# Expert weights in 16 KB runs per partition, with the model and expert channels dealt to partitions in a new order

**Profiler page.** One profiled execution on the slowest core, in us unless ns is written; L12 is line 12 of the kernel. 1 busy time (PEld: TensorE's weight loads), 2 busy tenths in 40 slices (PEclk: granted clock), 3 DMA queues, 4 the chain that ended last, 5 costly groups with the idle time before them and its releaser, 6 DMA issues.

```text
span 1357.7 us, 14459 instructions
## 1 busy us (share of the span) xinstructions
PE 1238.1 (91%) x5818; PEld 626.0 (46%) x5818; DVE 348.7 (26%) x683; ACT 157.8 (12%) x292; POOL 29.9 (2%) x60
## 2 busy tenths in 40 slices
PE   8999989999999998989888898988889898988988
PEld 7688687558553342433433243333424243433423
DVE  2656673221143030220303032120303022120303
ACT  3243311012210010000000010000001000000001
POOL 4000030000000000000000000000000000000000
PEclk9999999999979999999999999999999998999989
DMA  7313420261929999999999999999999999999995
GB/s 243 137 63 124 147 102 1 62 263 48 361 77 354 419 414 417 418 415 421 413 423 414 419 416 417 419 415 421 414 420 415 418 418 415 420 414 422 414 417 210
DMA packets 95987, 442.61 MB, mean 326 GB/s; under 512 B 11824, under 2 KB 11824, under 8 KB 63184
## 3 DMA queue, kind: packets, MB, share of 16 engines
q1 hardware_dynamic: 92400, 442.04, 81.0%
q10 hardware_dynamic: 3552, 0.08, 0.1%
HBM read 441.06 MB, written 1.05 MB: 326 GB/s over the span
## 4 chain that ended last, share of the span: by engine, by line
PE 64%; DMA 29%; ACT 2%; DVE 1%; issue 1%; SPq 1%; ACTq 0%; DVEq 0%
PE ps L1841 16%; DMA ring<-in_w_gate_up_dram 15%; PE ps L1798 13%; DMA kvx<-in_w_gate_up_dram 13%; PE ps L1297 9%; PE ps L1750 4%; PE ps L1757 4%; PE ps L1304 4%; PE ps L1538 2%; PE ps L1589 2%; DMA kvx<-in_w_down_dram 2%; ACT work L810 1%; SPq L441 1%; PE ps L1503 1%; PE ps L1514 1%
## 5 line engine op out<-in xcount | busy, mean ns | idle before, releaser
L1798 PE MATMUL ps<-ring,work 128*64 128x512 f32 x1536 | 358.8, 622 | 59.7 <-DMA ring<-in_w_gate_up_dram 59.7
L1798 PEld LDWEIGHTS ps<-ring,work 128*64 128x64 f32 x1536 | 116.9, 143 | 300.7 <-issue 266.5
L1841 PE MATMUL ps<-ring,work 128*64 128x512 f32 x768 | 170.1, 595 | 15.2 <-ACT work L810 15.2
L1231 DVE TENSOR_SCALAR work<-ps 128x512 f32<-128x512 f32 x32 | 22.1, 692 | 612.4 <-PE ps L1798 612.4
L1798 PE MATMUL ps<-early,work 128*64 128x512 f32 x256 | 114.5, 601 | 21.9 <-DMA kvx<-in_w_gate_up_dram 21.9
L1798 PE MATMUL ps<-kvx,work 128*64 128x512 f32 x256 | 114.8, 602 | 0.0
L1841 PEld LDWEIGHTS ps<-ring,work 128*64 128x64 f32 x768 | 59.1, 137 | 109.8 <-issue 98.9
L1297 PE MATMUL ps<-hT,ring 128*128 128x256 f32 x416 | 92.7, 384 | 1.5 <-DVE hT L866 1.5
L807 ACT ACTIVATE work<-work 128x512 f32<-128x512 f32 x32 | 20.2, 630 | 573.4 <-DVE work L1231 573.4
L1297 PEld LDWEIGHTS ps<-hT,ring 128*128 128x128 f32 x416 | 79.9, 193 | 13.6 <-issue 2.7
L1798 PEld LDWEIGHTS ps<-early,work 128*64 128x64 f32 x256 | 34.4, 138 | 94.6 <-issue 94.6
(11 more groups left out here) (297 smaller groups left out, 1053.1 us busy)
## 6 DMA issues: line engine op xcount, KB each, us to landing
ring<-in_w_gate_up_dram SPq DMA_DIRECT2D x96, 2048.0 KB, 24.7
ring<-in_w_down_dram SPq DMA_DIRECT2D x48, 2048.0 KB, 26.6
early<-in_w_gate_up_dram SPq DMA_DIRECT2D x16, 2048.0 KB, 24.8
kvx<-in_w_gate_up_dram SPq DMA_DIRECT2D x16, 2048.0 KB, 27.7
early<-in_w_down_dram SPq DMA_DIRECT2D x8, 2048.0 KB, 27.9
kvx<-in_w_down_dram SPq DMA_DIRECT2D x8, 2048.0 KB, 23.7
ring<-in_w_in_dram SPq DMA_DIRECT2D x7, 2048.0 KB, 8.5
ring<-in_w_xkv_dram SPq DMA_DIRECT2D x4, 2048.0 KB, 10.1
```

Source lines behind the costliest of these rows:

```text
L1231: V.tensor_scalar(gS[:, a, :], ps[a][:, :], LIMIT, None, ALU.min).then_inc(j_g, 1)
L1798: ins = M.matmul(ps[b][r, :], hgT[:, k, r], w[a][:, kk, WIDE * b:WIDE * b + WIDE], start=False, stop=(k == KD - 1))
L1841: ins = M.matmul(ps[4 + b][r, :], actT[:, k, r], w[a][:, kk, WIDE * b:WIDE * b + WIDE], start=(k == 0), stop=(k == KF - 1))
```

**Starting point.**

- median of 3 runs: 1361.92 us (1358.46 to 1364.01)
- profiled execution: 1359.5 us, span 1357.7 us
- TensorE matmul (PE) busy: 1238.1 us, 91% of the span
- VectorE (DVE) / ScalarE (ACT) busy: 348.7 us / 157.8 us
- mean granted TensorE clock: 0.974
- bytes moved by DMA: 442.61 MB, mean 326 GB/s, 95987 packets
- packets under 8 KB / under 2 KB: 63184 / 11824
- chain that ended last: PE 64%, DMA 29%, ACT 2%, DVE 1%

**Reference program.**

```python
def moe_ffn(h, w_router, b_router, w_gate_up, b_gate_up, w_down, b_down):
    ht = h.reshape(B * T, D)                     # 256 x 1024, h = rms_norm(x, moe_norm)
    logits = (ht @ w_router) + b_router          # 1024 x 32
    ...                                          # top 4, softmax -> combine (256 x 32)
    for e in range(N_EXPERTS):
        gu = ht @ w_gate_up[e] + b_gate_up[e]    # 1024 x 2048
        gate = jnp.minimum(gu[:, :D_EXPERT], SWIGLU_LIMIT)
        up = jnp.clip(gu[:, D_EXPERT:], -SWIGLU_LIMIT, SWIGLU_LIMIT)
        act = (up + 1.0) * (gate * jax.nn.sigmoid(SWIGLU_ALPHA * gate))
        y = y + combine[:, e:e + 1] * (act @ w_down[e] + b_down[e])   # 1024 x 1024
```

**Patch.** Each fill still reads the same 2 MB of HBM. Within it, partition p now gets neighbouring rows: rows 256q + 2p and 256q + 2p + 1 of gate/up, rows 512q + 4p to 512q + 4p + 3 of down. The contraction channels on partitions must be in the same order, so the router weights and the norm's gain are loaded in it, the normalised rows are written with their columns permuted, and the activation's transposes read every fourth column.

```diff
-        gu_v = w_gate_up[0].rearrange("e (k p) n -> e p k n", p=P)
-        dn_v = w_down[0].rearrange("e (k p) n -> e p k n", p=P)
+        gu_v = w_gate_up[0].rearrange("e (q p k) n -> e q p k n", p=P, k=2)
+        dn_v = w_down[0].rearrange("e (q p k) n -> e q p k n", p=P, k=4)
...
-                    src = view[bass.ds(e, 1), :, nk * q:nk * q + nk, :].rearrange("e p k n -> p (e k) n")
+                    src = view[bass.ds(e, 1), q, :, :, :].rearrange("e p k n -> p (e k) n")
                 sp.dma_start(slot(s).rearrange("p (k n) -> p k n", k=nk), src).then_inc(landed[s], 16)
...
-            load(wr[:, :, :], w_router[0].rearrange("(k p) n -> p k n", p=P))
+            load(wr[:, :, :].rearrange("p (q k) n -> p q k n", k=2), w_router[0].rearrange("(q p k) n -> p q k n", p=P, k=2))
...
-            load(gains[:, 3, :], moe_norm[0].rearrange("(k p) -> p k", p=P), s_par)
+            load(gains[:, 3, :].rearrange("p (q k) -> p q k", k=2), moe_norm[0].rearrange("(q p k) -> p q k", p=P, k=2), s_par)
...
-                    V.tensor_scalar(dst[:, tb, :], src[:, tb, :], r, None, ALU.mult).then_inc(s_hn, 1)
+                    d, s = dst[:, tb, :], src[:, tb, :]
+                    if pairs:
+                        d = d.rearrange("p (q k d) -> p q k d", q=4, k=2)
+                        s = s.rearrange("p (q d k) -> p q k d", q=4, k=2)
+                    V.tensor_scalar(d, s, r, None, ALU.mult).then_inc(s_hn, 1)
...
-            norm_rows(xs, hn, 4, [0])
+            norm_rows(xs, hn, 4, [0], pairs=True)
...
-                        ins = M.transpose(ps[a][:, P * k:P * k + P], aS[:, a, P * k:P * k + P], ident[:, :])
+                        ins = M.transpose(ps[a][:, P * k:P * k + P], aS[:, a, :].rearrange("p (d k) -> p k d", k=4)[:, k, :],
+                                          ident[:, :])
```

More of the change, by code:

```diff
@@ L437, in expert_fill @@
                 if isinstance(e, int):
-                    src = view[e, :, nk * q:nk * q + nk, :]
+                    src = view[e, q, :, :, :]
                 else:
-                    src = view[bass.ds(e, 1), :, nk * q:nk * q + nk, :].rearrange("e p k n -> p (e k) n")
+                    src = view[bass.ds(e, 1), q, :, :, :].rearrange("e p k n -> p (e k) n")
                 sp.dma_start(slot(s).rearrange("p (k n) -> p k n", k=nk), src).then_inc(landed[s], 16)
@@ L851, in root_wait, with norm_rows @@
                 dve.wait_ge(s_root, rooted[0])
-            def norm_rows(src, dst, cols, blocks=range(TB)):
+            def norm_rows(src, dst, cols, blocks=range(TB), pairs=False):
                 for tb in blocks:
@@ L1134, in _ @@
             residual("xo", range(3))
-            norm_rows(xs, hn, 4, [0])
+            norm_rows(xs, hn, 4, [0], pairs=True)
             turned("h3T", hT, 3, range(2))
             residual("xo", [3])
-            norm_rows(xs, hn, 4, [1])
+            norm_rows(xs, hn, 4, [1], pairs=True)
             turned("h3T", hT, 3, range(2, 4))
```

**Predicted.** The prediction took the weight stream to bound the expert loop: 1.5 to 1.6 us less a pair over 15.2 pairs saves 23 to 24 us, against at most 1.5 us once for strided reads, giving 1340 us, range 1326 to 1362.

**Outcome.** Change in run time: -1.6%.

The changed kernel takes 1339.47 us (median; 1336.58 to 1340.94) against 1361.31 us for the kernel before on the same chip: ratio 0.9837, 95% interval 0.981 to 0.9865, 21.8 us faster. The profiled execution has a span of 1336.7 us, 21.0 us less than before.

What follows compares the result with a forecast made beforehand.

Steps and rivals of the forecast that it cites:

- The stream binds, not TensorE: Expert-pair loop: the weight stream sets the pace, DMA share 1.02; TensorE works 58.47 of 70 us, 50.5 us of a pair.
- waits of more than 28 us for a gate/up fill: Chain of waits in the expert loop: each pair waits more than 28 us for a gate/up fill, two such 60.49 us apart.
- The price of a run: Weight fills: each run costs 9.0 ns on top of 150.8 ns per 4 KB, so 16 KB runs stream at 428 GB/s.
- The saving of a pair: Expert loop: a pair's fills take 58.8 us after, instead of 39.8 plus 20.5 us, 1.5 to 1.6 us less.
- The time of the kernel: Whole kernel: 15.2 pairs of saturated stream save 23 to 24 us; 1340 us predicted, chance of faster 0.74.
- The strided reads: Normalised rows and activation transposes: even doubled, 1.5 us once and 0.9 us a pair in TensorE's slack.
- The way in which it could have failed: Weight stream: engines collide in memory, 410 GB/s, 61.4 us a pair, kernel about 1378 us; no chance of its own given.
- The milder miss: Weight stream: nothing gained over 8 KB runs, only down fills gain 0.6 us a pair, about 9 us; no own chance given.

**Why the prediction was right, and which terms were off.**

**The main cause.** The expert stage is paced by the weight stream, whose DMA engines are busy all the time, and each run (one unbroken piece of memory for one partition) costs them a fixed time of about 8 ns beside its bytes. The change cut the runs from 65536 to 24576 for the same 402.7 MB; 40960 runs less at 8 ns, shared by 16 engines, are an estimate of 20.5 us. The stream went from 417 to 428 GB/s between 470 and 1280 us, a pair of experts from 60.49 to 59.07 us, and the kernel from 1361.3 to 1339.5 us. The number that shows it: with each partition's 16 KB at the same addresses but cut into four runs of 4 KB, the kernel took 1370.98 us, and cut into two of 8 KB, 1348.34 us.

**The stream binds, not TensorE: right.** The prediction read this from a DMA share of 1.02 next to a TensorE that was busy for 58.47 of 70 us. TensorE's total busy time stayed at 1238 us, and 20.8 of the 21.0 us of span came out of its idle time. Its work per pair was read too low, though: the 70 us stretch isn't a whole number of pairs and gave 50.5 us; it was also the lowest of nine such stretches, whose mean is 62.00 of 70 us. Between 470 and 1280 us TensorE was busy for 717.06 of 810 us before and 732.54 after, 53.5 us of 60.49 and 53.4 of 59.07. The forecast had 3 us more slack than there was, and it did not matter at 59 us a pair. It also spoke of waits of more than 28 us for a gate/up fill. Those are times from issue to landing; TensorE stood still for at most 3.1 us at a time, 79.2 us in all between 470 and 1280 us before and 60.9 after.

**The price of a run: right, about 1 ns high.** Two rates inside one pair, 422 GB/s with 8 KB runs and 410 with 4 KB runs, gave 150.8 ns for 4 KB of bytes and 9.0 ns for the run, and from that 428 GB/s for 16 KB. Whole stretches with a single run length now give, for one of 16 engines: 4 KB at 412 GB/s = 159.1 ns, 8 KB at 423 = 309.9 ns, 16 KB at 428 = 612.5 ns. The steps are 150.8 ns for 4 KB more and 302.6 ns for 8 KB more, which is a straight line with 7 to 8 ns left over for the run itself. The pair lengths of these three kernels, 61.42, 59.68 and 59.07 us with 6144, 3072 and 1536 runs, give 9.1 ns and 6.4 ns for the two steps and 8.2 ns over both. With 8.2 ns the kernels of mixed run lengths come to 60.38, 59.59 and 59.85 us a pair; 60.49, 59.56 and 59.77 were measured. So the price is known to within about 2 ns, and what is left for the addresses in these kernels is not above 0.2 us a pair. The Trainium skill, "DMA: Bandwidth & Descriptors", section "Where 436 GB/s comes from", puts a fabric ceiling of 435.2 GB/s on the 16 ports; the slope measured here, 4 KB in 150.8 to 151.3 ns, corresponds to 433 to 435 GB/s, which agrees. That section of the Trainium skill also says that between HBM and SBUF a limit of about 358 GB/s per core binds; the 428 GB/s measured here on one core lie above it, and the measurement decides. The same page's section "Why small descriptors are slow (HBM only)" in the Trainium skill names a fixed cost of about 3 cycles per packet, at the fabric's 850 MHz an estimate of 3.5 ns, and 32 bytes of descriptor, at the 27 GB/s of one engine here an estimate of 1.2 ns; the 7 to 8 ns measured here are more than both together.

**The saving of a pair: right in kind, a little high.** 1.5 to 1.6 us was forecast, 1.42 us measured. The surplus is rounding in the subtraction: a pair has 2560 runs less, which at the forecast's own 9.0 ns and 16 engines is 1.44 us. With the down weights alone in long runs a pair took 0.93 us less, with the gate/up weights alone 0.72 us less, where about 0.9 and 0.6 us were expected. The two exceed the 1.42 us of both together by 0.2 us. That is no more than the scatter: executions of one kernel differ by 3 to 7 us, which would be 0.2 to 0.4 us a pair, and the stream's own rate adds up, from 417 to 424 and 421 GB/s with one half each and to 428 with both.

**The time of the kernel: close in part by luck.** The forecast took 23 to 24 us off 1361.9 us and allowed 1.5 us once for normalised rows read with a stride; counted together that gives 1339.4 to 1340.4 us. At 1.44 us a pair its 15.2 pairs would have given 21.9 us, and the 1.5 us did not come. The two misses had opposite signs, and the stated 1340 us lies 0.5 us from the result. In the profiled executions the stretch from that normalisation to the end became 22.8 us shorter, which is 16 pairs at 1.42 us. It began 1.75 us later (386.07 us against 384.32), which is not the change's doing: with the same change and 8 KB runs it began at 384.5 us.

**The strided reads cost next to nothing: right, and less than allowed for.** The forecast allowed 1.5 us once for the normalised rows and 0.9 us a pair for transposes that read every fourth column. The row instruction took 0.77 us before and after; the four transposes took 0.49 to 0.50 us instead of 0.45 us, in time that TensorE has to spare.

**The way in which it could have failed did not come.** The fear was that long runs of neighbouring partitions make the engines collide in memory, with the stream back at 410 GB/s and about 1378 us. The stream ran at 428 GB/s. The milder miss, a stream that gains nothing above 8 KB, is refuted too: with everything in 8 KB runs the kernel takes 8.9 us more than with 16 KB runs.

**What to carry to other kernels.**

When the DMA share is 1.0 and transfers of different run lengths follow each other, their two rates in the profile give the price of a run and of a byte, and from them the rate of a longer run (here 428 GB/s forecast for 16 KB and 428 measured); here 7 to 8 ns a run, worth 2.7% of the stream from 4 KB to 8 KB and 1.2% more from 8 KB to 16 KB. The order of a contraction is free, so rows can be dealt to partitions such that each partition's share of a fill is one run, if both operands of every matmul use the same order. The gain arrives in full only while the stream is the limit: TensorE's work of a pair is now 53.4 of 59.07 us (732.54 of 810 us busy), so a further saving of more than 5 us a pair would meet it, by this estimate.

**What the runs showed that was not expected.**

- **Short runs hold up the queue that issues them.** The instruction that issues a fill took 0.33 to 0.43 us throughout when all runs were 16 KB; with 4 KB runs for down it took far longer. Between 470 and 1280 us, kernel before (ns min/median/max):

```profile
L441 SPq DMA_DIRECT2D ring<-in_w_down_dram x40: 372/2508/7957, 516.2 to 1256.9; - x40
...
L441 SPq DMA_DIRECT2D early<-in_w_down_dram x7: 409/9098/9137, 470.7 to 1188.2; - x7
```

  Kernel after:

```profile
L441 SPq DMA_DIRECT2D ring<-in_w_down_dram x40: 332/333/333, 517.6 to 1230.7; - x40
...
L441 SPq DMA_DIRECT2D early<-in_w_down_dram x7: 328/333/333, 472.1 to 1171.1; - x7
```

  With 4 KB runs everywhere most issues took 4 to 5 us, about what one fill takes to stream. From 751 to 781 us they took 4.68 to 4.88 us each with 0.2 us between them. So the issuing queue itself is a rival for what sets the rate. The other runs speak against it. With only the down weights in 16 KB runs the ring's down issues took 0.33 to 0.35 us and its gate/up issues 0.37 us in the median, and the gate/up stretches still ran at 421 GB/s. With 8 KB runs everywhere the ring's issues took 0.54 us in the median, and the step to 16 KB runs still gained 8.9 us. The 4 KB rate lies on the straight line through the other two, and the DMA engines were fully busy in it (share 1.03). What a request behind such a long issue would lose was not measured.
- **Time from issue to landing is no measure of speed here.** Its median over the same stretch rose from 25.7 to 27.3 us while the stream got faster, and with 4 KB runs everywhere, in the slowest kernel, it was 23.5 us. The likely reason, not tested by itself, is that issues which don't stall come earlier, so a fill waits longer behind the others.
- **A stride did not slow VectorE.** The normalisation of 128x1024 float32 took 754 ns with its input read at every second element, as it did with neighbouring ones. The strided transposes on TensorE went from 273 to 283 ns, their weight loads from 140 to 209 ns.
